# Layer 1's convolution: the copy of the turned rows and all first taps on ScalarE, and a later switch of Silu's place

### What is the reference?

```python
def conv_ffn(h, buf, w_up, conv_w, conv_b, w_down):
    T = h.shape[1]
    u = h @ w_up
    ue = jnp.concatenate([buf.astype(u.dtype), u], axis=1)
    c = ue[:, 0:T] * conv_w[0]
    for j in range(1, CONV_W):          # CONV_W = 3
        c = c + ue[:, j:j + T] * conv_w[j]
    c = c + conv_b
    g, val = jnp.split(c, 2, axis=-1)
    y = (jax.nn.silu(g) * val) @ w_down
    return y, ue[:, -(CONV_W - 1):]
```

### What does the change do?

The copy of the turned rows to `up_cols` moves from VectorE to ScalarE. ScalarE also makes the first tap (scale and bias in one activation) of all four blocks of a chunk, or of the two gate blocks in the last chunk; GpSimd keeps the value blocks of the last chunk, the tails and the state columns. In ScalarE's order this `first_tap` of chunk i - 1 stands at the head of iteration i (behind the first roundings for i = 1 and 2). The copy of up rows stays ahead of Silu until i = 9; it is behind Silu at i = 1 and from i = 10 (NCH - 1) on.

```diff
@@ ffn1_act
             for i in range(NCH + 2):
+                if 3 <= i <= NCH:
+                    first_tap(act, i - 1)
                 round_to(act, ahead(i, (12, 10, 11)[min(i, 2)]))
-
-                early = i == 1 or i > NCH // 2
+                if 1 <= i <= 2:
+                    first_tap(act, i - 1)
+
+                early = i == 1 or i >= NCH - 1
                 if i and early:
                     ffn1_silu(act, i)
@@ new
+        def first_tap(act, c):
+            s = c % 2
+            act.wait_ge(t_full, c + 1)
+            if c >= 2:
+                act.wait_ge(tails1, c - 1)
+                act.wait_ge(convb, 4 * (c - 1))
+                act.wait_ge(y1_lo, c - 1)
+            act.activation(U4[s][:, :, 2:2 + N1], PS[:, TB[s], 0:4 * N1].rearrange("p (j t) -> p j t", j=4), ACT.Copy)\
+                .then_inc(u_cols, 1)
+            act.wait_ge(u_cols, c + 1)
+            act.wait_ge(st1_set, c + 1)
+            for j in range(4 if c < NCH - 1 else 2):
+                t = tile1(c, j)
+                act.activation(C4[s][:, j, :], U4[s][:, j, 0:N1], ACT.Identity, scale=CWT[:, 1, 0, t:t + 1],
+                               bias=CWT[:, 1, 3, t:t + 1]).then_inc(tap0c, 1)
@@ ffn1_silu, last chunk
-                act.wait_ge(u_cols, NCH)
-                act.wait_ge(st1_set, NCH)
-                act.wait_ge(y1_lo, NCH - 2)
-                for j in range(2):
-                    t = tile1(c, j)
-                    act.activation(C4[c % 2][:, j, :], U4[c % 2][:, j, 0:N1], ACT.Identity, scale=CWT[:, 1, 0, t:t + 1],
-                                   bias=CWT[:, 1, 3, t:t + 1]).then_inc(tap0c, 1)
                 silu_block(act, 0)
@@ last_chunk
-                    v.wait_ge(tap0b if a else tap0c, (4 * c if a else 0) + b + 1)
+                    v.wait_ge(tap0b if a else tap0c, b + 1 if a else 4 * c + b + 1)
@@ ffn1_dve
-                    v.wait_ge(t_full, c + 1)
-                    if c >= 2:
-                        v.wait_ge(tails1, c - 1)
-                    v.tensor_copy(U4[s][:, :, 2:2 + N1], PS[:, TB[s], 0:4 * N1].rearrange("p (j t) -> p j t", j=4))\
-                        .then_inc(u_cols, 1)
                     rest_to(v, ahead(i, 8 if i > 1 else 5))
...
-                        v.wait_ge(tap0b if tap == 1 else tap1b, 4 * c + j + 1)
+                        v.wait_ge(tap0c if tap == 1 else tap1b, 4 * c + j + 1)
@@ ffn1_pool
-                if c >= 2:
-
+                if c == NCH - 1:
                     pool.wait_ge(y1_lo, c - 1)
-                for j in range(0 if c < NCH - 1 else 2, 4):
+                for j in range(2, 4 if c == NCH - 1 else 2):
```

### What did one profiled run look like?

The page is one execution under the profiler, slowest core; times in us unless marked ns, Lnnn a source line. Parts: engine busy times, 40 slices in busy tenths (PEclk is TensorE's granted clock), DMA queues, the critical chain, the costliest instruction groups (busy, mean ns, idle before and its releaser), DMA issues.

```text
span 566.8 us, 11850 instructions; the slowest of 8 cores (565.0 to 566.8 us)
## 1 busy us (share of the span) xinstructions
PE 536.4 (95%) x3681; PEld 476.3 (84%) x3681; DVE 435.4 (77%) x745; ACT 334.3 (59%) x579; POOL 165.3 (29%) x314
## 2 busy tenths in 40 slices
PE   3999999999999999999999999999998989988993
PEld 2999999999999999999999999999876545545552
DVE  3868745797896859999999991478575779998994
ACT  5575632553456657676776760576576675756553
POOL 4100600412300224555555520121720015352531
PEclk9999999999999999999999999999999999998999
DMA  7954632202130898555554444756589899997501
GB/s 185 317 171 154 204 112 75 76 2 76 56 126 8 264 327 282 170 184 161 177 176 163 147 157 153 211 177 198 176 235 306 274 322 317 338 342 224 190 1 31
DMA packets 30926, 102.92 MB, mean 182 GB/s; under 512 B 3814, under 2 KB 6298, under 8 KB 30864
## 3 DMA queue, kind: packets, MB, share of 16 engines
q1 hardware_dynamic: 30064, 100.84, 55.5%
q0 software_dynamic: 656, 1.29, 0.9%
q10 hardware_dynamic: 144, 0.02, 0.0%
HBM read 100.30 MB, written 1.95 MB: 180 GB/s over the span
## 4 chain that ended last, share of the span: by engine, by line
PE 76%; DVE 6%; issue 6%; ACT 5%; DMA 3%; POOL 2%; SPq 1%; ACTq 0%; DVEq 0%; POOLq 0%
PE ps L505 34%; PE ps L1247 12%; PE ps L659 8%; DVE w_lo L487 3%; ACT w_hi L478 3%; DMA w_raw<-in_w_tiles 3%; PE ps L1883 3%; POOL conv_out L2113 2%; PE ps L1185 2%; PE ps L1912 2%; PE ps L1416 2%; PE ps L548 2%; PE ps L1879 1%; DVE conv_out L2012 1%; PE ps L700 1%
## 5 line engine op out<-in xcount | busy, mean ns | idle before, releaser
L487 DVE TENSOR_TENSOR w_lo<-w_raw,w_hi 128x1024 fp32r<-128x1024 f32 (+1 forms) x173 | 205.4, 1213 | 8.2 <-ACT w_hi L478 7.9
L478 ACT ACTIVATE w_hi<-w_raw 128x1024 fp32r<-128x1024 f32 (+1 forms) x173 | 172.8, 1037 | 14.7 <-PE ps L505 10.7
L505 PE MATMUL ps<-x_act_hi,w_hi 128*128 128x274 f32 x488 | 142.6, 292 | 0.4 <-DVE x_act_lo L1310 0.4
L505 PE MATMUL ps<-x_act_lo,w_hi 128*128 128x274 f32 x488 | 141.8, 291 | 0.0
L505 PE MATMUL ps<-x_act_hi,w_lo 128*128 128x274 f32 x488 | 141.5, 290 | 0.0
L505 PEld LDWEIGHTS ps<-x_act_lo,w_hi 128*128 128x128 f32 x488 | 92.5, 190 | 0.1
L505 PEld LDWEIGHTS ps<-x_act_hi,w_hi 128*128 128x128 f32 x488 | 92.0, 189 | 0.7 <-issue 0.6
L505 PEld LDWEIGHTS ps<-x_act_hi,w_lo 128*128 128x128 f32 x488 | 92.1, 189 | 0.0
L2113 POOL TENSOR_SCALAR conv_out<-up_cols,conv_taps 128x82 f32<-128x82 f32 x42 | 33.9, 817 | 99.7 <-DVE up_cols L2056 99.7
L1247 PE MATMUL ps<-gated_hi,w_hi 128*128 128x274 f32 x176 | 51.0, 290 | 0.0
L1247 PE MATMUL ps<-gated_lo,w_hi 128*128 128x274 f32 x176 | 51.0, 290 | 0.0
(11 more groups left out here) (335 smaller groups left out, 1143.1 us busy)
## 6 DMA issues: line engine op xcount, KB each, us to landing
w_raw<-in_w_tiles SPq DMA_DIRECT2D x176, 512.0 KB, 6.1
w_raw<-in_w_tiles SPq DMA_DIRECT2D x8, 384.0 KB, 3.1
x_act<-in_x_act SPq DMA_DIRECT2D x8, 137.0 KB, 4.2
x_hist<-in_x_hist SPq DMA_DIRECT2D x8, 127.0 KB, 5.2
consts<-in_consts SPq DMA_DIRECT2D x1, 731.0 KB, 10.1
sample_state<-in_state_gla SPq DMA_DIRECT2D x1, 512.0 KB, 6.1
out_gla_p<-prompt_state_new SPq DMA_DIRECT2D x1, 512.0 KB, 2.8
out_gla_s<-sample_state_new SPq DMA_DIRECT2D x1, 512.0 KB, 3.6
```

What stands on the lines that cost most here:

```text
L478: act.activation(WH[HSLOT[m]][:, 0:width(m)], WRAW[SLOT[m]][:, 0:width(m)], ACT.Copy).then_inc(w_hi, 1)
L487: v.tensor_tensor(WL[SLOT[m]][:, 0:w], WRAW[SLOT[m]][:, 0:w], f32(WH[HSLOT[m]][:, 0:w]), ALU.subtract)\
L505: mm = pe.matmul(out, w[SLOT[n] if w is WL else HSLOT[n]][:, c], x[:, k, cols], start=k == 0 and a == 0, stop=k == KT - 1 and a == 2)
```

### How fast was the old version?

| what | value |
|---|---|
| time, median of 3 runs | 568.36 us (568.15 to 568.37) |
| the profiled execution's own time, and its span | 568.39 us, span 566.8 us |
| spans of the 8 cores, granted clock | 565.0 to 566.8 us, 0.991 to 0.995 |
| busy over the span: PE, DVE, ACT, POOL | 536.4, 435.4, 334.3, 165.3 us |
| busy from 455 to 557 us (102 us): PE, DVE, ACT, POOL | 94.46, 90.47, 62.91, 40.47 us |
| PE waits for ACT's up_rows (L1955) there | 5.4 us in two waits, the longest 4.2 us |

### What was predicted before the run?

The prediction took VectorE to bound layer 1's feed-forward before the change and TensorE after it. Gains of 2.2, about 1.5, 1 and 1 us, less 0.9, made 4.8 us, so 563.6 us, range 561.3 to 566.8.

### What happened to the run time?

Faster: a run takes 1.3% less time than it did.

| | before | after |
|---|---|---|
| time | 568.37 us (568.15 to 569.54) | 560.77, 561.22 and 561.60 us |
| ratio, 95% interval | | 0.9866 (0.9849 to 0.9883) |
| span of the profiled execution | 566.8 us | 558.9 us |
| from the start of TensorE's first turn to the start of the first y_rows | 99.15 us | 91.97 us |

What follows compares the result with a forecast made beforehand.

Steps and rivals of the forecast that it cites:

- VectorE sets the pace and TensorE's chunk of about 9.0 us becomes the limit: Layer 1's feed-forward: VectorE's chunk falls from 9.26 to about 8.5 us, so TensorE's 9.02 us becomes the limit.
- The long wait of TensorE at the switch (where Silu moves ahead of the copy of up rows) only used up its lead: TensorE's 4.15 us wait where Silu moves ahead only used up its lead over VectorE, apart from some lower-clock matmuls behind it.
- ScalarE has room: Feed-forward stage: four taps and a copy add 2.3 us a chunk, 25 us over eleven; 88 of 102 us busy fits.
- The feared case: ScalarE hands over up rows late every chunk; TensorE waits, loses clock; chunk 9.5 us, kernel about 570.5 us; slower: chance 0.09.
- VectorE works off part of its lag behind TensorE, about 1.5 us: Feed-forward stage: VectorE, with the shorter chunk, catches up part of its lag behind TensorE, a gain of about 1.5 us.
- The pace gives 2.2 us: Feed-forward stage: nine chunks, each 0.24 us shorter as TensorE's 9.02 us replaces VectorE's 9.26 us, give 2.2 us.
- The gap behind the switch: Behind TensorE's long wait, where Silu moves ahead of the copy of up rows: gap and lower clock, 1 us gained.
- The end of the stage: Last chunk: the copy no longer queues behind VectorE's remainders, a gain of 1 us.
- The start: First chunk: its taps now stand behind a rounding on ScalarE, a loss of 0.9 us.

### Why the prediction had the mechanism right and the size too small

**The main cause, shown.** The kernel got 7.6 us faster (ratio 0.9866) because VectorE's chunk of layer 1's feed-forward fell from 9.27 us to 8.13 us, below the 8.96 us that TensorE needs for one. Before, VectorE set the end of that stage (from TensorE's first turn of up rows, the four transposes of a chunk, to the first y_rows); after, TensorE does, busy without a gap from the third chunk until the last one. With three spare copies (1.31 us) added to VectorE's chunk in the changed kernel the Silus of neighbouring chunks came 9.36 us apart, the stage took 98.6 to 99.6 us again (99.1 before, 92.0 with the change), and the kernel's ratio to the one before was 0.9986 (0.9965 to 1.0006).

**"VectorE sets the pace and TensorE's chunk of about 9.0 us becomes the limit": right.** TensorE's turns stand 8.96 us apart after the change (9.02 forecast), and VectorE waits about 1.0 us for Silu (0.78 to 1.01) in each of the chunks 4 to 8.

**"The long wait of TensorE at the switch (where Silu moves ahead of the copy of up rows) only used up its lead": right.** Moving the switch alone, in the kernel before, gave a ratio of 0.9985 (0.9958 to 1.0011); TensorE's 4.15 us of waiting left chunk 6 and came back as 3.19 us at chunk 10. With the switch put back in the changed kernel TensorE waited for up rows 1.9 us in all, against 1.8, and never at the switch. In the kernel before, the removed wait was worth the 1.0 us gap that came behind it (0.9 us of the stage), no more.

**"ScalarE has room": right.** It took the copy at 0.43 us and four taps in 1.50 us (0.45 us each, overlapping), 1.9 us a chunk where 2.3 was forecast, and waited about 1.1 us for TensorE ahead of the middle chunks' copies of up rows. The feared case, in which it hands them over late in every chunk, did not come.

**"VectorE works off part of its lag behind TensorE, about 1.5 us": this step failed; counted along the Silus, the term was worth 3.0 us.** Three distances between the Silus of neighbouring chunks were shorter than TensorE's 8.96 us: 8.02, 8.22 and 7.63 us, together 3.0 us. The first two, 1.7 us, come of VectorE's own pace. The forecast took the copy (0.49 us) and most of a wait of 0.31 us off VectorE's 9.26 us and came to about 8.5 us a chunk; where VectorE waits for nobody it needs 8.13. The missing part was hidden in a busy row. Eight tap operations took 2.13 us in one row, and with all first taps ready they take 1.80. Read one by one (timelines of VectorE and of GpSimd in the kernel before, core 3), three of the eight took 0.37 or 0.38 us instead of 0.29 to 0.30 while GpSimd's taps ran beside them, and the second one also stood about 0.1 us for GpSimd's second tap:

```profile
508.55 0.38 DVE L2012 SCALAR_TENSOR_TENSOR conv_out<-up_cols,conv_taps,conv_out 128x82 f32<-128x82 f32 x1 [0.31 <-POOL conv_out L2113]
508.94 0.38 DVE L2012 SCALAR_TENSOR_TENSOR conv_out<-up_cols,conv_taps,conv_out 128x82 f32<-128x82 f32 x1
```

The last short distance, 7.63 us, came where Silu goes ahead of the copy of up rows again and is no longer held by TensorE; the forecast had no term for it. It belongs to the place of that switch and not to the gain of the stage: with the switch put back it came four chunks earlier (7.64 us), the end took 10.17 us instead of 9.08, and the stage, with the cost of a lower clock subtracted, was no longer (91.7 us).

**"The pace gives 2.2 us": a little small.** Nine distances between Silus at 9.27 - 8.96 = 0.31 us, less 0.11 for a first distance that was already 9.16, are 2.7 us. The forecast had read 9.02 us for TensorE off a single pair of turns.

**The smaller terms.** The gap behind the switch was 1.0 us, as forecast; of it VectorE spent 0.92 us waiting for ScalarE's high part of the product. The end of the stage (Silu of chunk 9 to the first y_rows) went from 10.33 to 9.08 us, 1.25 where 1.0 was said. The start cost 0.76 us, 0.9 forecast: from the first turn to the first Silu it now takes 5.23 instead of 4.47 us.

**The sum.** 2.7 + 3.0 + 1.0 + 1.25 - 0.76 = 7.2 us, which is the stage's 99.15 - 91.97. The forecast had 4.8 us, and 1.5 of the missing 2.4 are the lag. The split follows the Silus; it says where the time went, and not that each term could be had by itself. The range ended at 561.3 us and the kernel took 560.8.

**What each part was worth.** The two moves are not additive. All that follows has the late switch. With the copy alone on ScalarE (first taps on GpSimd, late switch) the stage took 93.8 us, with the first taps alone on it (copy on VectorE) 94.5 us: 5.3 and 4.6 us of the 7.2. Either one brings VectorE's chunk under TensorE's, and what the second adds is only lag worked off faster and shorter ends. The late switch added nothing to the two: put back, it left a stage of 91.7 us once the clock was subtracted. The figure for the taps alone also holds a cost of order: there ScalarE waited 1.87 us ahead of chunk 2's first taps for VectorE's copy, and TensorE then 1.28 us for the up rows behind it.

The Trainium skill, in "Perfetto Trace Analysis", section "Optimizing Scalar/DVE Operations", says that moving operations from a full VectorE to ScalarE can pay, and that moving them to GpSimd might not, as the two share a read port. The traces agree with both halves: four first taps took 1.5 us on ScalarE, and on GpSimd 3.5 us, with VectorE waiting for them and three of its own taps 0.08 us longer beside them.

**What stays open.** For the run with the switch put back, the cost of the lower clock (0.86 and 0.85 in two stretches of 10 us) was worked out from the turns' spacing and subtracted; such a run at full clock was not made. And the changed kernel was not run on the chip of that run and of those with the copy back, the switch alone and the three copies: the ratios of the first two (0.9949 and 0.9936) fall short of 0.9866 by more than their traces say, and how much of that is the chip's lower clock was not measured.

### What carries over to other kernels?

Where the engine that sets the pace (VectorE) runs only a few per cent above the next one (TensorE), find both costs of a chunk: what a relief of the first is worth is capped by their distance, here 0.31 us a chunk, plus the lag that it can work off, here as much again. Take the pacing engine's own cost from a stretch in which it waits for nobody, and don't trust a merged row of operations to be all work of its own: here 0.33 of 2.13 us was another engine's, as longer operations and a short wait. A long wait of an engine that runs ahead is no gain to be had: here its cause was moved, and the wait appeared elsewhere; what tells is whether the pacing engine's distances change.

### What did the runs show of the hardware that was not expected?

GpSimd's tiny copies got slower when its real work was taken away. The copies of 128 x 8 elements took 0.19 to 0.28 us before, behind the taps, and up to 1.20 us after. First the kernel before (timeline of GpSimd, core 3), then the changed kernel (the same view, core 5):

```profile
496.99 3.48 POOL L2113 TENSOR_SCALAR conv_out<-up_cols,conv_taps 128x82 f32<-128x82 f32 x4 [5.23 <-DVE up_cols L2056]
...
500.54 0.28 POOL L2118 COPY conv_tails<-up_cols 128x8 f32<-128x8 f32 x1
```

```profile
502.30 1.20 POOL L2125 COPY conv_tails<-up_cols 128x8 f32<-128x8 f32 x1
503.44 1.20 POOL L2107 COPY up_cols<-conv_state 128x8 f32<-128x8 f32 x1
```

After, they run beside VectorE's row of four subtractions of 1.22 us each, from 499.95 to 504.58 us, and each lasts about as long as one of those. The taps were held in the same way. In chunk 0, with no subtraction beside them, the four took 1.68 us. In the middle chunks of the kernel before they took 3.48 us, and the first alone 2.18 of them: it ended at 508.44 us, 0.2 us behind VectorE's two subtractions. With the taps back on GpSimd in the changed kernel they began inside the row of four subtractions and took 4.38 us, 3.08 of them the first (timelines of GpSimd, core 3 before, and core 2 with the taps back):

```profile
506.26 2.18 POOL L2113 TENSOR_SCALAR conv_out<-up_cols,conv_taps 128x82 f32<-128x82 f32 x1 [5.23 <-DVE up_cols L2056]
```

```profile
502.78 4.38 POOL L2122 TENSOR_SCALAR conv_out<-up_cols,conv_taps 128x82 f32<-128x82 f32 x4 [3.83 <-ACT up_cols L1996]
```

So VectorE waited for GpSimd's first tap while its own subtractions held that tap up.

The Trainium skill ("SBUF — State Buffer", section "Who interferes with whom") states that a VectorE instruction with two SBUF inputs contends with a GpSimd instruction that reads SBUF, since its second input comes through the shared read interface. The traces agree, as the subtraction has two such inputs and the stretched copies and taps read SBUF. That this contention is what held them was not tested by a run of its own. The slow copies cost nothing that the trace shows: no wait of another engine in the stage ends at one of them.
